# The last four weight slabs taken bank by bank, the final mean and variance by statistics instructions, and the samples stored by one transfer

**Profile.** How to read it: one execution, slowest core, us unless ns; L and a number is a source line. 1 busy time by engine, 2 the same in 40 slices (tenths; PEclk the granted TensorE clock), 3 DMA queues, 4 the chain that set the end, 5 groups by cost and what they waited for, 6 DMA issues and landing times.

```text
span 2834.2 us, 55837 instructions
## 1 busy us (share of the span) xinstructions
PE 2731.9 (96%) x23596; PEld 2647.1 (93%) x23596; DVE 1642.8 (58%) x1765; ACT 1173.2 (41%) x1457; POOL 0.2 (0%) x4
## 2 busy tenths in 40 slices
PE   6999999999999999999999999998999999999996
PEld 5988899889999999999999989887999999999996
DVE  6556547669454545444486674576874545455445
ACT  4345333446333333333364453353553333333333
POOL 0000000000000000000000000000000000000000
PEclk9999999999999999999999999999999999999998
DMA  4635334445655555555564542252655555555552
GB/s 152 201 97 160 91 91 130 140 152 169 188 177 177 177 176 178 176 179 171 179 209 136 174 113 88 83 159 90 189 186 181 174 181 174 180 176 194 187 179 98
DMA packets 280232, 447.30 MB, mean 158 GB/s; under 512 B 45390, under 2 KB 76168, under 8 KB 279760
## 3 DMA queue, kind: packets, MB, share of 16 engines
q1 hardware_dynamic: 278424, 441.46, 49.9%
q10 hardware_dynamic: 1634, 3.28, 0.4%
HBM read 432.90 MB, written 11.78 MB: 157 GB/s over the span
## 4 chain that ended last, share of the span: by engine, by line
PE 88%; DVE 7%; ACT 3%; issue 1%; DMA 0%; ACTq 0%; DVEq 0%
PE psum L690 20%; PE psum L691 20%; PE psum L689 20%; PE psum L722 6%; PE psum L723 5%; PE psum L724 5%; DVE w_lo L1707 2%; ACT w_hi L1297 1%; PE psum L712 1%; PE psum L713 1%; PE psum L714 1%; PE psum L924 1%; PE psum L1091 1%; PE psum L1076 1%; PE psum L1080 1%
## 5 line engine op out<-in xcount | busy, mean ns | idle before, releaser
L1703 DVE TENSOR_TENSOR w_lo<-w_raw,w_hi 128x1024 fp32r<-128x1024 f32 x496 | 605.4, 1225 | 697.0 <-ACT w_hi L1284 695.0
L1284 ACT ACTIVATE w_hi<-w_raw 128x1024 fp32r<-128x1024 f32 x508 | 537.8, 1061 | 914.6 <-PE psum L691 895.0
L689 PE MATMUL psum<-x_hi,w_lo 128*128 128x264 f32 (+3 forms) x3072 | 879.3, 286 | 6.6 <-DVE x_lo L1905 6.6
L691 PE MATMUL psum<-x_hi,w_hi 128*128 128x264 f32 (+3 forms) x3072 | 880.0, 286 | 0.0
L690 PE MATMUL psum<-x_lo,w_hi 128*128 128x264 f32 (+3 forms) x3072 | 879.2, 286 | 0.0
L689 PEld LDWEIGHTS psum<-x_hi,w_lo 128*128 128x128 f32 x3072 | 582.5, 190 | 8.0 <-issue 7.3
L690 PEld LDWEIGHTS psum<-x_lo,w_hi 128*128 128x128 f32 x3072 | 581.9, 189 | 0.2
L691 PEld LDWEIGHTS psum<-x_hi,w_hi 128*128 128x128 f32 x3072 | 580.8, 189 | 0.0
L1707 DVE TENSOR_TENSOR w_lo<-w_raw,w_hi 128x1024 fp32r<-128x1024 f32 x304 | 368.4, 1223 | 226.4 <-ACT w_hi L1297 206.7
L1297 ACT ACTIVATE w_hi<-w_raw 128x1024 fp32r<-128x1024 f32 x292 | 304.6, 1055 | 317.0 <-PE psum L724 237.2
L722 PE MATMUL psum<-x_hi,w_lo 128*128 128x264 f32 (+1 forms) x1376 | 411.9, 299 | 6.8 <-DVE w_lo L1707 3.8
(11 more groups left out here) (502 smaller groups left out, 2522.2 us busy)
## 6 DMA issues: line engine op xcount, KB each, us to landing
w_raw<-in_w_in SPq DMA_DIRECT2D x192, 512.0 KB, 3.6
w_raw<-in_w_gate SPq DMA_DIRECT2D x176, 512.0 KB, 3.6
w_raw<-in_w_up SPq DMA_DIRECT2D x176, 512.0 KB, 4.0
w_raw<-in_w_down SPq DMA_DIRECT2D x176, 512.0 KB, 4.2
w_raw<-in_w_out SPq DMA_DIRECT2D x64, 512.0 KB, 3.9
w_raw<-in_w_in SPq DMA_DIRECT2D x16, 262.0 KB, 2.8
r_sample<-in_state_ret SPq DMA_DIRECT2D x6, 512.0 KB, 7.5
out_s_ret<-r_sample SPq DMA_DIRECT2D x6, 512.0 KB, 6.0
```

Of the source, the lines that this page charges most:

```text
L689: mm(out, w1, bh[:, k, 0:nt], start=(k == 0), stop=False)
L691: last = mm(out, w0, bh[:, k, 0:nt], start=False, stop=(k == last_k))
L1284: A(wh[:, j, :, :], raw[:, j, :, :], ACT.Copy).then_inc(S.hi_ready, 1)
L1703: TT(wl[:, j, :, :], raw[:, j, :, :], wh[:, j, :, :].bitcast(F32), ALU.subtract).then_inc(S.lo_ready, 1)
```

**Starting point.**

| what | value |
|---|---|
| time, median of 3 runs | 2834.75 us (2832.88 to 2835.0) |
| the profiled execution's own time | 2835.95 us |
| its span, first to last instruction | 2834.2 us |
| granted TensorE clock, mean | 0.987 |
| TensorE busy | 2731.9 us (96%) |
| VectorE busy | 1642.8 us (58%) |
| ScalarE busy | 1173.2 us (41%) |
| TensorE, 2796.80 to 2808.60 us | 11.71 us busy, 96 matmuls, clock 1.00 |
| VectorE, 2808.60 to 2815.70 us | 6.01 us busy of 7.10 |
| VectorE, 2815.70 to 2827.50 us | 11.66 us busy of 11.80 |
| all engines, 2827.50 to 2834.20 us | 0.00 us busy, 48 GB/s stored |

**Task.**

```python
D_MODEL, SEQ, DEC_BATCH, DEPTH, D_FF = 2048, 256, 8, 2, 5632

def _layernorm(x, g, b):
    xf = x.astype(jnp.float32)
    mu = jnp.mean(xf, -1, keepdims=True)
    var = jnp.mean(jnp.square(xf - mu), -1, keepdims=True)
    return ((xf - mu) * lax.rsqrt(var + LN_EPS) * g + b).astype(x.dtype)

# end of _layer
    hdn = jax.nn.silu(x1 @ lp['w_gate']) * (x1 @ lp['w_up'])
    x2 = _layernorm(ALPHA * x1 + hdn @ lp['w_down'], lp['ln2_g'], lp['ln2_b'])
# outputs: y_prompt (1, 256, 2048), y_sample (8, 1, 2048), and the states
```

**Modification.** Three things. The four last slabs (84 to 87) are no longer used one after the other over four banks; all four are taken for bank 4, then for bank 5, 6 and 7. As each bank ends, VectorE adds it to the residual, and TensorE turns that block of 128 columns behind the next bank. The sums, the centring and the squares of the last layer norm are replaced by `bn_stats` on four pieces of 512 columns (the last one in parts of 384 and 128) and a `bn_aggr` for each 128 tokens; the first three pieces are done at k == 48, 68 and 80. The samples' 16 stores become one, and their normalising moves from behind the prompt's passes into them, after five of the eight pieces.

```diff
--- before.py
+++ after.py
@@ -299,13 +299,11 @@
     gcol = over_x("y_gain_columns", 8 * D, [128, 2, 128])
     mod8 = at("same_sample", P_END, [128, 128])
     rsm = at("y_sample_columns", P_END + 512, [128, 128])
-    ycol = at("y_columns", P_END + T * 4, [128, 16, 2])
-    nc_, s4, ss, yd, yv, ysd, nmu = (ycol[:, i, :] for i in range(7))
-    sm1, nms, sm2, sds = (ycol[:, 8 + i, 0:1] for i in range(4))
-
-    def squares_of(q):
-
-        return (gu if q % 2 else sg)[:, :, :].rearrange("p a t -> p (a t)")[:, 0:2 * GC].rearrange("p (t c) -> p t c", t=2)
+    ycol = at("y_columns", P_END + T * 4, [128, 40, 2])
+    yst = ycol[:, 0:30, :].rearrange("p a b -> p (a b)").rearrange("p (t k) -> p t k", t=2)
+    ymv, ysd, yroot = ycol[:, 30:32, :], ycol[:, 32, :], ycol[:, 33, :]
+    sm1, nms, sm2, sds = (ycol[:, 34 + i, 0:1] for i in range(4))
+    YB = 4 * DOWN_SLABS - 4
 
     x_tok = at("x_rows", 0, [128, 3, D])
     sel_raw = at("selectors_loaded", P_RW, [32 + RW_HEADS, AH + 4, 128])
@@ -653,14 +651,12 @@
 
             for t in range(2):
                 for q in range(4):
-                    sp.wait_ge(S.ln_folded, 2 * DEPTH + 4 * t + q + 1)
+                    sp.wait_ge(S.ln_folded, 2 * DEPTH + 4 * t + q + (2 if 4 * t + q > 4 else 1))
                     sp.dma_start(o['y_prompt'][0, 128 * t:128 * t + 128, GC * q:GC * q + GC], Y[:, t, GC * q:GC * q + GC]).then_inc(S.y_stored, 16)
-                if t == 0:
-                    continue
-                sp.wait_ge(S.ln_folded, 2 * DEPTH + 9)
-                for b in range(KB):
-                    sp.dma_start(o['y_sample'][:, 0, 128 * b:128 * b + 128], ysm[NS * b:NS * b + NS, :]).then_inc(S.y_stored, 16)
-            sp.wait_ge(S.y_stored, 16 * (8 + KB))
+                    if 4 * t + q == 4:
+                        sp.wait_ge(S.ln_folded, 2 * DEPTH + 6)
+                        sp.dma_start(o['y_sample'][:, 0, :].rearrange("s (b c) -> b s c", c=128), ysm[:, :]).then_inc(S.y_stored, 16)
+            sp.wait_ge(S.y_stored, 16 * 9)
 
             sp.wait_ge(S.shift_stored, 32 * DEPTH)
             sp.wait_ge(S.rw_stored, 16 * 4 * DEPTH)
@@ -1235,13 +1231,13 @@
             l = DEPTH - 1
             s, g0 = slab0(l, 'down'), group0(l, 'down')
 
-            def turn(blk, bank0, c0=0, n=4):
+            def turn(blk, bank0, n=4):
 
                 for b in range(n):
                     for t in range(2):
-                        last = tr(ps[:, bank0 + t, c0 + 128 * b:c0 + 128 * b + 128], R[:, blk + b, 128 * t:128 * t + 128], ident)
+                        last = tr(ps[:, bank0 + t, 128 * b:128 * b + 128], R[:, blk + b, 128 * t:128 * t + 128], ident)
                 return last
-            for j in range(4 * DOWN_SLABS):
+            for j in range(YB):
                 g = j // DOWN_SLABS
                 if j == DOWN_SLABS - 2:
                     pe.wait_ge(S.hidden_ready, FF_GROUPS * DEPTH)
@@ -1258,16 +1254,34 @@
                 product(s + j, j, g0 + g, 2 * (j % DOWN_SLABS), FB - 1, hh, hl, T, setat=4 * (g % 2))
 
             pe.wait_ge(S.y_rows, 3)
-            for i in range(2):
-                pe.wait_ge(S.ln_scaled, 10 * DEPTH + i + 1)
-                last = turn(12 + 2 * i, 0, 256 * i, 2)
-            last.then_inc(S.y_turned, 1)
-            pe.wait_ge(S.ln_scaled, 10 * DEPTH + 3)
-            tr(ps[:, 2, 256:384], rsm[:, :], ident).then_inc(S.y_turned, 1)
+            for n in range(4):
+                for j in range(YB, YB + 4):
+                    if n == 0:
+                        pe.wait_ge(S.lo_ready, s + j + 1)
+                    for h in range(2):
+                        k = 2 * (j % DOWN_SLABS) + h
+                        w0 = wh[:, j % RING, h, 128 * n:128 * n + 128]
+                        w1 = wl[:, j % RING, h, 128 * n:128 * n + 128]
+                        out = ps[:, 4 + n, 0:T]
+                        mm(out, w1, hh[:, k, 0:T], start=False, stop=False)
+                        mm(out, w0, hl[:, k, 0:T], start=False, stop=False)
+                        last = mm(out, w0, hh[:, k, 0:T], start=False, stop=(k == FB - 1))
+                last.then_inc(S.slab_used, 1)
+                if n:
+                    pe.wait_ge(S.ln_scaled, 10 * DEPTH + n)
+                    if n == 3:
+                        pe.wait_ge(S.y_rows, 4)
+                    turn(11 + n, 2 * ((n - 1) % 2), 1).then_inc(S.y_turned, 1)
+            pe.wait_ge(S.ln_scaled, 10 * DEPTH + 4)
+            pe.wait_ge(S.y_rows, 5)
+            turn(15, 2, 1).then_inc(S.y_turned, 1)
+            pe.wait_ge(S.ln_scaled, 10 * DEPTH + 5)
+            pe.wait_ge(S.y_rows, 6)
+            tr(ps[:, 0, 128:256], rsm[:, :], ident).then_inc(S.y_turned, 1)
             pe.wait_ge(S.start_loaded, 96)
             for i, x in enumerate((sm1, sm2)):
                 pe.wait_ge(S.ln_sum, 2 * DEPTH + 2 + i)
-                mm(ps[:, 3, i:i + 1], mod8[:, :], x, start=True, stop=True).then_inc(S.ln_sum_all, 1)
+                mm(ps[:, 1, 128 + i:129 + i], mod8[:, :], x, start=True, stop=True).then_inc(S.ln_sum_all, 1)
 
 
         @block.scalar
@@ -1657,31 +1671,22 @@
                         if g == 2:
                             last = A(gains_s[:, :, :].rearrange("p a f -> p (a f)"), ps[:, 2, 0:256], ACT.Copy)
                         last.then_inc(S.y_rows, 1)
-                    act.wait_ge(S.ln_centered, 8 * DEPTH + 1)
-                    for q in range(3):
-                        if q == 2:
-                            act.wait_ge(S.ln_centered, 8 * DEPTH + 2)
-                        for t in range(2):
-                            last = A(squares_of(q)[:, t, :], Y[:, t, GC * q:GC * q + GC], ACT.Square, bias=nc_[:, t:t + 1])
-                        last.then_inc(S.ln_squared, 1)
-                    own(A(ycol[:, 7, :], eps[:, 0:2], ACT.Sqrt))
-            act.wait_ge(S.y_turned, 4)
-            own(A(Y[:, 0, 3 * GC:], ps[:, 0, :], ACT.Copy))
-            act.sem_inc(S.y_rows, 1)
-            act.wait_ge(S.ln_centered, 8 * DEPTH + 3)
-            A(squares_of(1)[:, 0, :], Y[:, 0, 3 * GC:], ACT.Square, bias=nc_[:, 0:1])
-            act.wait_ge(S.ln_centered, 8 * DEPTH + 4)
-            A(squares_of(1)[:, 1, :], Y[:, 1, 3 * GC:], ACT.Square, bias=nc_[:, 1:2]).then_inc(S.ln_squared, 1)
-            act.wait_ge(S.y_turned, 5)
-            own(A(ysm[:, :], ps[:, 2, 256:384], ACT.Copy))
-            act.sem_inc(S.y_rows, 1)
+                    own(A(yroot, eps[:, 0:2], ACT.Sqrt))
+            for n in range(4):
+                act.wait_ge(S.y_turned, 4 + n)
+                c = 3 * GC + 128 * n
+                for t in range(1 if n == 3 else 2):
+                    last = A(Y[:, t, c:c + 128], ps[:, 2 * (n % 2) + t, 0:128], ACT.Copy)
+                last.then_inc(S.y_rows, 1)
             act.wait_ge(S.ln_sum, 2 * DEPTH + 1)
-            A(ysd, yv, ACT.Sqrt, bias=eps[:, 0:1]).then_inc(S.ln_std, 1)
+            A(ysd, ymv[:, :, 1], ACT.Sqrt, bias=eps[:, 0:1]).then_inc(S.ln_std, 1)
+            act.wait_ge(S.y_turned, 8)
+            A(ysm[:, :], ps[:, 0, 128:256], ACT.Copy).then_inc(S.y_rows, 1)
             act.wait_ge(S.ln_sum_all, 2 * DEPTH + 1)
-            own(A(nms, ps[:, 3, 0:1], ACT.Copy, scale=-1.0 / D))
+            own(A(nms, ps[:, 1, 128:129], ACT.Copy, scale=-1.0 / D))
             A(ysq_s[:, :], ysm[:, :], ACT.Square, bias=nms).then_inc(S.ln_squared, 1)
             act.wait_ge(S.ln_sum_all, 2 * DEPTH + 2)
-            A(sds, ps[:, 3, 1:2], ACT.Sqrt, bias=eps[:, 0:1], scale=1.0 / D).then_inc(S.ln_std, 1)
+            A(sds, ps[:, 1, 129:130], ACT.Sqrt, bias=eps[:, 0:1], scale=1.0 / D).then_inc(S.ln_std, 1)
 
 
         @block.vector
@@ -2489,41 +2494,30 @@
                     dve.wait_ge(S.slab_used, s + DOWN_SLABS * (i + 1))
                     TT(Rb, Rb, ps[:, 4 * (i % 2):4 * (i % 2) + 4, 0:T], ALU.add).then_inc(S.evacuated, 1)
                     dve.wait_ge(S.evacuated, g0 + i + 1)
-                if k == 80:
-                    dve.wait_ge(S.y_rows, 3)
-                    own(v.tensor_reduce(s4, Y[:, :, 0:3 * GC], AX.X, ALU.add))
-                    TS(nc_, s4, -1.0 / (3 * GC), None, ALU.mult).then_inc(S.ln_centered, 1)
-            for q in range(3):
-                dve.wait_ge(S.ln_squared, 8 * DEPTH + q + 1)
-                dst = yd if q else ss
-                ins = v.tensor_reduce(dst, squares_of(q), AX.X, ALU.add)
-                if q == 0:
-                    own(ins)
-                    dve.sem_inc(S.ln_centered, 1)
-                if q:
-                    own(ins)
-                    own(TT(ss, ss, yd, ALU.add))
-            dve.wait_ge(S.slab_used, s + 4 * DOWN_SLABS)
-            for i in range(2):
-                Rb = R[:, 12 + 2 * i:14 + 2 * i, :]
-                TT(Rb, Rb, ps[:, 4 + 2 * i:6 + 2 * i, 0:T], ALU.add).then_inc(S.ln_scaled, 1)
-            dve.sem_inc(S.ln_centered, 1)
-            dve.wait_ge(S.ln_scaled, 10 * DEPTH + 2)
+                if k in (48, 68, 80):
+
```

(51 more changed lines are left out.)

**Predicted.** TensorE bounds until about 2808.6 us; the change acts on the 25.6 us behind. Last bank near 2809.5, first pass 2813.9, last pass 2825.7, span end 2828.3 us; predicted time 2828.9 us, between 2826.4 and 2831.4.

**After the run.** The edit hardly moved the run time (-0.23%).

| | before | after |
|---|---|---|
| time, median | 2834.09 us (2831.51 to 2838.45) | 2827.4 us (2825.6 to 2830.5) |
| ratio | | 0.9977, 95% interval 0.9969 to 0.9984 |
| span of the profiled execution | 2834.2 us | 2825.0 us |
| granted TensorE clock | 0.987 | 0.987 |
| VectorE busy | 1642.8 us | 1637.3 us |

The medians are of 14 executions each: 6.7 us less, or 0.23%, with an interval from 0.16 to 0.31%. So the kernel is faster, but whether by more than 0.2% is left open.

A forecast was written before the change was run, and what follows sets the result against it.

The forecast's parts named there:

- the way from the last bank to the first normalising pass: Tail behind the last matmul: last bank ends near 2809.5 us, first normalising pass begins near 2813.9 us.
- what follows VectorE: End of the kernel: last pass ends near 2825.7 us, a prompt store takes 2.6 us, span ends near 2828.3 us.
- The last thing becomes a prompt store: End of the span: a 256 KB prompt store replaces sixteen issues of 5.38 us as last; end 5.9 us earlier.
- the completion: Behind the last prompt store's traffic, up to the end of the span: 0.7 us, within the 2.6 us.
- The move of the samples leaves VectorE's work as it was: Normalising passes: with the samples' three short steps they keep their 11.75 us of VectorE.
- Bank by bank costs TensorE 0.3 us of stall and 0.6 us of transposes: Last four slabs on TensorE: 0.3 us stall, 0.6 us for two transpose blocks; last bank ends near 2809.5 us.
- The stall: TensorE at slab 87: wanted near 2799.0 us, its low part done at 2799.2 us, some 0.3 us lost.
- The first pass comes 1.8 us earlier: Start of the last layer norm's normalising passes: near 2813.9 us instead of 2815.7 us.
- The last transposes: Between the last bank's addition and the statistics: the last two transposes take 0.4 us.
- The short steps behind: After the aggregations, before the first pass: root, samples' sum and reciprocal take 1.2 us.
- The danger that the statistics run at half the reduction's rate: Tail statistics: with a microsecond of TensorE stall by banks, gain under 5.7 us, time 2830.5 us; no separate chance given.

The follow-up runs named there:

- the third variant: The changed kernel with the last four slabs used in order instead of bank by bank, statistics kept: 2830.57 us, ratio 0.9984 to the kernel before.

**Why the prediction was right.**

The prediction was 2828.9 us, between 2826.4 and 2831.4, and it called faster by over 0.2% and within 0.2% about as likely (0.50 and 0.47). The measured interval holds both. Measured were 2827.4 us against 2834.09 us, ratio 0.9977 (0.9969 to 0.9984). It forecast a gain of 5.9 us; the medians differ by 6.7 us and the two profiles, counted from the same point of the work (the high part of weight slab 87), by 6.15 us.

That the sum came out so close is in part luck. Counted from the same point, the forecast puts the end at 31.4 us and the profile at 31.16: the way from the last bank to the first normalising pass was put 0.58 us too long, and what follows VectorE 0.39 us too short.

**Main cause: the number of store issues at the end.** Most of the gain comes from storing the samples with one transfer instead of sixteen. The sixteen stores of the samples took 5.38 us to issue, all behind the last instruction of VectorE; one store is issued in 0.66 us. With that store alone put into the kernel before, the end came 4.26 us earlier in the profile, and the time was 2830.63 us (ratio 0.9984, 0.9974 to 0.9994). With only the sixteen stores put back into the changed kernel, the end came 3.58 us later. So this part is 3.6 to 4.3 of the 6.15 us, from both sides. By the medians of these runs, it is 4.5 us from the one side (2830.63 against 2835.1 for the kernel before in the executions beside it) and 3.8 us from the other (2831.19 with the sixteen back, 2827.4 without).

The three parts and the move, added one after the other, each as the end of the span of one profile, counted from that point. The medians are too coarse to tell the last three steps apart: against the kernel before, the third variant is 4.5 us faster and the change 6.7 us, but the intervals of the two overlap.

| kernel | end of the span | step |
|---|---|---|
| before | 37.31 us | |
| one store for the samples | 33.05 us | -4.26 |
| and the samples moved into the passes | 33.59 us | +0.54 |
| and mean and variance by statistics | 31.86 us | -1.73 |
| and the last four slabs bank by bank (the change) | 31.16 us | -0.70 |

Point by point:

- *The last thing becomes a prompt store that takes 2.6 us from its data to the end.* The mechanism was right. The span ended 2.99 us after VectorE's last instruction, and the whole stretch behind VectorE shrank from 6.77 to 2.99 us, 3.8 us. This term was 0.4 us too small, and what was too small in it is the completion, the time from the end of the traffic to the end of the span. It was put at 0.7 us, about what lies behind the traffic of the last store of 4 KB in the kernel before (windows: stretch, busy us by engine, clock, DMA share, GB/s):

```profile
2833.00:2833.50 0.50, 0.00 (x0) 0.00 (x0) 0.00 (x0) 0.00 (x0) 0.00 (x0) 0.50 0.06 12
2833.50:2834.20 0.70, 0.00 (x0) 0.00 (x0) 0.00 (x0) 0.00 (x0) 0.00 (x0) 0.50 0.00 0
```

  In the changed kernel, whose last store has 256 KB, the traffic had stopped by 2824.0 us and the span ended at 2825.0, so at least 1.0 us lay behind it. By the profile of the changed kernel the prompt stores took 2.4 us from issue to landing (2.6 us the slowest) and the samples' one store of 64 KB 2.1 us. The Trainium skill ("DMA: Bandwidth & Descriptors", "Anatomy of one DMA — SWDGE (gpsimd) path") gives, as a fit to transfers issued by GpSimd, about 2.0 us fixed plus the bytes at 436 GB/s; an estimate from it is 2.6 us for 256 KB and 2.15 us for 64 KB. These stores are issued by SyncE, and the trace agrees with that estimate within 0.2 us.
- *The move of the samples leaves VectorE's work as it was.* Right: from the first pass to VectorE's end it was 11.72 us before and 11.73 us after. The move alone made the end 0.54 us later; a store of 256 KB is now last instead of one of 64 KB. Nor does it hide issues: with sixteen stores at the new place, the last three prompt stores waited behind them in the queue until 2824.66 us of that span, though VectorE had ended at 2822.54.
- *Bank by bank costs TensorE 0.3 us of stall and 0.6 us of transposes.* Measured together 0.89 us: the last addition starts 12.62 us instead of 11.73 us after the common point. The parts were off in opposite ways. The first matmul on slab 87 came 0.56 us after its neighbour where 0.12 us is the usual step, 0.44 us lost, for it waited until VectorE had the low part ready. The stall was put too low because slab 84 was taken to start near 2796.8 us of the kernel before; its first matmul starts there at 2796.63. The two pairs of transposes cost about 0.23 us each.
- *The first pass comes 1.8 us earlier.* It came 2.38 us earlier. The term that was mis-sized is the way from the last bank to the first pass. Its listed steps add up to 4.1 us, but the times given, 2809.5 to 2813.9 us, allow 4.4: a slip of 0.3 us. Measured were 3.82 us. Two statistics of 384 columns took 1.02 us, the copy and the two short ones 0.8 us, and the two aggregations 0.45 us, all near the estimates (0.9, 0.8, 0.4). The last transposes, for which 0.4 us were allowed, were not on the chain: VectorE went on while TensorE turned the last block, and a copy of the samples' columns of 0.23 us stood there instead, so that the first statistics started 0.69 us after the addition began, not 0.8. The short steps behind (root, samples' sum, reciprocal) took 0.9 instead of 1.2 us, which is most of the rest.
- *The danger that the statistics run at half the reduction's rate.* It did not come: 512 columns took 0.69 us with 0.60 us between two starts, and a reduction over 1024 columns takes 1.22 us. The same rate, but one walk gives mean and variance, where the kernel before walked twice (a sum, then a sum of squares) and waited through six small steps.

This is what the chain of waits of the changed kernel shows between the last bank and the first pass (start us, length us, what):

```profile
2806.46 0.44 DVE resid L2506
2806.90 0.02 issue
2806.92 0.23 DVE y_sample_columns L2508
2807.15 0.01 issue
2807.15 1.02 DVE y_columns L2511 x2
2808.17 0.20 DVE y_tokens L2513
2808.37 0.03 issue
2808.40 0.29 DVE y_columns L2514
2808.69 0.20 DVE y_columns L2516
2808.89 0.02 issue
2808.92 0.45 DVE y_columns L2518 x2
2809.37 0.02 issue
2809.39 0.29 ACT y_columns L1682
2809.69 0.17 ACT y_sample_rows L1684
2809.86 0.03 issue
2809.88 0.04 DVE y_columns L2521
```

No transpose is left in it, and nearly all of it is VectorE. The rows at 2809.69 and 2809.88 are the samples' copy and sum, which stand ahead of the prompt's reciprocal although the prompt doesn't need them. The root is ready at 2809.68 us and the reciprocal that waits for it starts at 2810.09, 0.41 us later; in the kernel before it started 0.04 us after the root. Whether another order gives these tenths back was not tried.

Why only 0.70 us from the banks: with the slabs in order the stretch from the last bank to the first pass took 5.42 us, bank by bank 3.82 us, 1.60 us less. But TensorE ended 0.96 us later between these two kernels (12.62 against 11.66 us), so more than half was paid back before the stretch began. TensorE sets the pace until that moment, so the stall and the transposes ahead of the last matmul, 0.44 us and twice 0.23 us, show in full: against the kernel before, the last addition starts 0.89 us later.

**What to carry to other kernels.**

Count the issues that stand behind the last compute instruction: here sixteen stores of only 4 KB took about 0.34 us of the queue each, and a store of 256 KB takes 0.33 to 0.36 us to issue. Moving them earlier helps only if no store that matters stands behind them in the same queue. After such a change, look at how long the store that is now last needs to complete. When work is pulled ahead of the last matmul of a kernel bound by TensorE, set the time it adds there against what it takes off the tail; here 0.96 us was paid for 1.60. To compare tails between profiles, count from an event that both kernels reach in the same way, not from the start of the span.

**What the runs showed of the hardware that was not expected.**

An issue's time did not follow the bytes, nor the number of pieces. A store of 4 KB took 0.29 to 0.31 us to issue, and a prompt store of 256 KB, which goes out in 128 pieces of 2 KB, 0.33 to 0.36 us in the changed kernel. The samples' one store of 64 KB, in 128 pieces of 512 bytes, took 0.66 us. Its target is the only one of the three addressed in three dimensions (block, sample, column); whether that is the reason was not tested.

Kernels whose work is equal up to the high part of slab 87 reached it at different times: the two that differ from the kernel before only in the samples' last steps and stores got there at 2796.35 and 2794.11 us, the kernel before at 2796.89 us. A difference of 2 to 3 us between two single spans is therefore no evidence here. About half of this scatter arises in one place. Near 2674 us TensorE stands idle once for 2.65 us in every one of the six kernels (before, changed and the four variants). In three of them (the one before, the one with only the store changed, and the change without its order by banks) the granted clock then fell and 48 to 50 matmuls ran in the 10 us from 2670; in the other three it stayed at 1.00 and 60 or 61 ran. Here are the kernel before, and the kernel before with one store for the samples, moved into the passes (windows as above):

```profile
2670.00:2680.00 10.00, 7.35 (x50) 7.17 (x49) 5.89 (x5) 2.12 (x2) 0.00 (x0) 0.85 0.27 89
```

```profile
2670.00:2680.00 10.00, 7.35 (x60) 7.17 (x59) 5.88 (x5) 2.13 (x3) 0.00 (x0) 1.00 0.37 120
```

In the kernel before, the two microseconds from 2678 had a clock of 0.50, the lower level of 1.2 GHz. At 0.12 us for a matmul, ten to thirteen fewer are 1.2 to 1.6 us. The two groups do not follow the change: these last two kernels are equal up to there and fall into different ones. Why the clock fell in some executions and not in others stays open.
